# A mixture-of-experts stage on one core: gate and up as three fp32r products with the tokens stationary

**Profiler page.** The page is one execution under the profiler, slowest core; times in us unless marked ns, Lnnn a source line. Parts: engine busy times, 40 slices in busy tenths (PEclk is TensorE's granted clock), DMA queues, the critical chain, the costliest instruction groups (busy, mean ns, idle before and its releaser), DMA issues. The chain is left out here.

```text
span 960.9 us, 13628 instructions
## 1 busy us (share of the span) xinstructions
PE 859.2 (89%) x5240; PEld 749.0 (78%) x5240; DVE 410.5 (43%) x582; ACT 267.5 (28%) x354; POOL 153.8 (16%) x258
## 2 busy tenths in 40 slices
PE   7989999999999999999999879998499999999500
PEld 3468889999999999999999568887488888888300
DVE  1368785482451524424152554655511111111176
ACT  2343322311231322213131323342122222222252
POOL 2023330000000000000000021011223333333131
PEclk9999999999999999999999999999589999999855
DMA  9801215604535141533504347323778999971185
GB/s 339 317 2 67 87 66 181 215 1 129 181 100 172 53 155 47 176 109 96 174 23 176 101 142 277 122 90 141 296 280 318 341 339 337 352 281 60 70 315 185
DMA packets 111134, 166.14 MB, mean 173 GB/s; under 512 B 11911, under 2 KB 83687, under 8 KB 110039
## 3 DMA queue, kind: packets, MB, share of 16 engines
q1 hardware_dynamic: 96471, 138.64, 41.9%
q0 software_dynamic: 10656, 21.53, 5.9%
q10 hardware_dynamic: 3960, 5.33, 1.6%
HBM read 147.94 MB, written 34.40 MB: 190 GB/s over the span
## 5 line engine op out<-in xcount | busy, mean ns | idle before, releaser
L1864 PE MATMUL PS<-hT_hi,w_hi 128*128 128x344 f32 x672 | 146.7, 327 | 0.0
L1864 PE MATMUL PS<-hT_lo,w_hi 128*128 128x344 f32 x672 | 142.7, 320 | 0.0
L1864 PE MATMUL PS<-hT_hi,w_lo 128*128 128x344 f32 x672 | 141.6, 319 | 0.0
L2082 PEld LDWEIGHTS PS<-hgT,wgu 128*128 128x128 f32 x1024 | 122.0, 196 | 16.5 <-issue 13.9
L2082 PE MATMUL PS<-hgT,wgu 128*128 128x128 f32 x1024 | 122.5, 279 | 1.6 <-DVE hgT L1719 1.6
L1864 PEld LDWEIGHTS PS<-hT_hi,w_hi 128*128 128x128 f32 x672 | 112.4, 188 | 3.4 <-issue 3.3
L1864 PEld LDWEIGHTS PS<-hT_lo,w_hi 128*128 128x128 f32 x672 | 113.6, 189 | 0.0
L1864 PEld LDWEIGHTS PS<-hT_hi,w_lo 128*128 128x128 f32 x672 | 111.9, 188 | 0.0
L1719 DVE COPY hgT<-PS 128x512 f32<-128x512 f32 x32 | 22.1, 692 | 164.9 <-PE PS L2075 164.9
L1368 DVE TENSOR_TENSOR w_lo<-wraw,w_hi 128x1024 fp32r<-128x1024 f32 x28 | 34.2, 1222 | 84.7 <-ACT w_hi L1052 84.7
L1987 PE MATMUL PS<-wo_hi,mt_hi 128*128 128x512 f32 (+1 forms) x144 | 58.6, 407 | 8.7 <-DVE mt_lo L1525 8.7
(11 more groups left out here) (240 smaller groups left out, 1238.2 us busy)
## 6 DMA issues: line engine op xcount, KB each, us to landing
ada_raw<-in_w_ada_dram SPq DMA_DIRECT2D x16, 1024.0 KB, 7.3
wgu<-in_w_exp_gate_dram SPq DMA_DIRECT2D x32, 512.0 KB, 4.8
wgu<-in_w_exp_up_dram SPq DMA_DIRECT2D x32, 512.0 KB, 10.1
wd<-in_w_exp_down_dram SPq DMA_DIRECT2D x32, 512.0 KB, 10.4
wraw<-in_w_in_dram SPq DMA_DIRECT2D x28, 512.0 KB, 6.9
adaV<-in_w_ada_dram SPq DMA_DIRECT2D x8, 1024.0 KB, 11.1
yg<-expert_outs SPq DMA_DIRECT2D x8, 1024.0 KB, 6.8
merged<-mg POOLq DMA_DIRECT2D x8, 516.0 KB, 2.9
```

What stands on the lines that cost most here:

```text
L1864: mm = pe.matmul(PS[:, REGION[region] + t, 0:THIRD], a[hslot][:, k, :], b[:, k, t * THIRD:(t + 1) * THIRD], start=(k == 0 and j == 0), sto ...
L2082: mm = pe.matmul(PS[:, bank, j * P:(j + 1) * P], wgu_[:, j, k, :], hgt[:, k, :], start=(k == 0), stop=(k == KD - 1))
```

**Old kernel.**

| what | value |
|---|---|
| median of three runs | 959.74 us |
| the profiled execution's own time | 962.58 us |
| its span | 960.9 us |
| TensorE products / weight loads busy | 859.2 us (89%) / 749.0 us (78%) |
| VectorE / ScalarE / GpSimd busy | 410.5 / 267.5 / 153.8 us |
| DMA | 166.14 MB, mean 173 GB/s |
| first gate and up product to the last down product | 700 to 902 us of the span |
| read-back of the answers on the chain of waits | 910 to 948 us |

**Task.**

```python
gate = jnp.einsum("btd,edf->btef", h, w_exp_gate)
up = jnp.einsum("btd,edf->btef", h, w_exp_up)
act = jax.nn.silu(gate) * up * combine[..., None].astype(h.dtype)
return jnp.einsum("btef,efd->btd", act, w_exp_down)
```

**Change tried.** Gate and up are now formed with the tokens stationary, so the product has tokens as rows and 2 x 128 features as columns. Each operand is split into a high part rounded to fp32r and the rest (low): ScalarE makes `wgu_hi` and `hgT_hi`, VectorE `wgu_lo` (in place of the raw weights) and `hgT_lo`; three products (high x high, low x high, high x low) for each of eight k make 24 of 256 columns. The activation has tokens as rows, so TensorE turns it once (128 x 128) and VectorE copies it before down. TensorE turns the rows of expert n+1 ahead of gate and up of expert n, where it did so behind them. GpSimd's scatter stands six experts behind the gathers in place of four. Experts 3 to 7 are loaded in one go as soon as the output projection is done, without the waits for the list and the first gather. The product of G2b with g_post2 moves from behind the loop to ahead of it.

```diff
@@ -315,19 +316,29 @@
 
         spare = Place(nc, spare_at, big.at)
         first, second = Place(nc, keep.end, keep.end + 4 * KD * D), Place(nc, ada_at, ada_at + 4 * KD * D)
-        wgu, wd = [], []
+        wgu, wgu_lo, wd = [], [], []
         for i in range(RING):
             at = spare if i in (0, 2) else Place(nc, big.at, big.at + 12 * D) if i == 1 else first if i < 6 else second
+            here = at.at
             wgu.append(at(f"wgu{i}", [P, 2, KD, FE], F32))
+            wgu_lo.append(Place(nc, here, at.at)(f"wgu_lo{i}", [P, 2, KD, FE], F32R))
             wd.append(wd0 if i == 0 else wd2 if i == 2 else (second if i == 5 else at)(f"wd{i}", [P, D], F32))
         e = Place(nc, xw_at, xw_at + 8 * D)
         hg = [e(f"hg{i}", [P, D], F32) for i in range(2)]
         e = Place(nc, moe_at, END)
         hg += [e(f"hg{i}", [P, D], F32) for i in range(2, HG)]
-        hgT = [e(f"hgT{i}", [P, KD, P], F32) for i in range(2)]
+        hgT = Place(nc, e.at, END)("hgT", [P, KD, P], F32)
+        hgT_hi = [e(f"hgT_hi{i}", [P, KD, P], F32R) for i in range(2)]
+        hgT_lo = [second("hgT_lo0", [P, KD, P], F32R), e("hgT_lo1", [P, KD, P], F32R)]
         ysb = e("ysb", [P, 2, D], F32)
-        sil = e("sil", [P, 2, P], F32)
+
+        assert e.at <= wd_at
+        e = Place(nc, c_at, c_end)
+        sil = e("sil", [P, P], F32)
+        act_rows = e("act_rows", [P, 2, FE], F32)
         actT = e("actT", [P, 2, P], F32)
+
+        wgu_hi = [Place(nc, mt_at + i * 8 * D, spare_at)(f"wgu_hi{i}", [P, 2, KD, FE], F32R) for i in range(2)]
         g_post2 = Place(nc, spare_at - 8 * D, spare_at)("g_post2", [P, D], F32)
 
         e = Place(nc, keep.end, big.at)
...
@@ -721,13 +736,11 @@
                 load_expert(n)
 
 
-            sp.wait_ge(list_made, 3)
             load_gate_up(6, 6)
-            sp.wait_ge(hg_in[0], 16)
             load_down(6, 6)
             load_gate_up(RING - 1, RING - 1)
+            load_down(RING - 1, RING - 1)
             load_gate_up(RING, 0)
-            load_down(RING - 1, RING - 1)
 
             def load_step(n, s, uses, looped):
 
...
@@ -935,7 +948,7 @@
                                         ysb[:, s % 2, :], None,
                                         bounds_check=2 * TOK - 1, oob_is_err=False).then_inc(eo_out[s % 2], 16)
 
-            LAG = 4
+            LAG = 6
 
             def e_step(n, s, oct_, looped):
                 if looped or n < NE:
...
@@ -1205,12 +1218,17 @@
             act.wait_ge(h2_out[0], 16 * 5)
             act.wait_ge(h2_out[1], 16 * 4)
 
-            def turned_b(n, s):
+            def weights_high(n, s, oct_):
+                act.wait_ge(we_in[s], oct_ * 48 + 48)
+                wait(act, gu_mm, n - 1)
+                act.activation(wgu_hi[s % 2][:, :, :, :], wgu[s][:, :, :, :], ACT.Copy).then_inc(wgu_hi_made, 1)
+
+            def rows_high(n, s):
                 par = s % 2
                 act.wait_ge(hg_tr, n + 1)
                 wait(act, gu_mm, n - 1)
-                act.activation(hgT[par][:, 4:8, :].rearrange("p k n -> p (k n)"), PS[:, 1, :], ACT.Copy
-                               ).then_inc(hgT_b, 1)
+                act.activation(hgT_hi[par][:, :, :].rearrange("p k n -> p (k n)"), banks(0, 2), ACT.Copy
+                               ).then_inc(hgT_hi_made, 1)
 
             def store_e(n, s, uses):
                 par = s % 2
...
@@ -1222,15 +1240,22 @@
             def e_step(n, s, oct_, looped):
                 par = s % 2
                 if looped or n + 1 < NE:
-                    turned_b(n + 1, s + 1)
+                    rows_high(n + 1, s + 1)
                 if looped or n < NE:
                     act.wait_ge(gu_mm, n + 1)
-                    wait(act, act_made, n - 1)
-                    act.activation(sil[:, par, :], PS[:, 2 + par, 0:P], ACT.Silu).then_inc(silu_made, 1)
+                    wait(act, act_made, n)
+                    act.activation(sil[:, :], PS[:, 2 + par, 0:FE], ACT.Silu).then_inc(silu_made, 1)
+                if looped or n + 2 < NE:
+                    weights_high(n + 2, (s + 2) % RING, oct_ + (s + 2) // RING)
                 if looped or n >= 1:
                     store_e(n - 1, s + 1, oct_ * (RING // 2) + (s - 1) // 2)
 
-            turned_b(0, 0)
+            act.wait_ge(y_mm, NQ)
+            act.wait_ge(ht_lo_made, 2 * NQ)
+            weights_high(0, 0, 0)
+            act.wait_ge(rows_made, 6)
+            weights_high(1, 1, 0)
+            rows_high(0, 0)
             run_steps(act, e_step, 0, NE + 1, RING, NE - RING, RING)
 
             act.wait_ge(cnt_made, 2)
...
@@ -1712,30 +1737,46 @@
             dve.tensor_copy(most_u[:, :], most[:, :]).then_inc(cnt_made, 1)
 
 
-            def turned_a(n, s):
-                par = s % 2
-                dve.wait_ge(hg_tr, n + 1)
-                wait(dve, gu_mm, n - 1)
-                dve.tensor_copy(hgT[par][:, 0:4, :].rearrange("p k n -> p (k n)"), PS[:, 0, :]).then_inc(hgT_a, 1)
-
-            def e_step(n, s, oct_, looped):
-                par = s % 2
-                if looped or n + 1 < NE:
-                    turned_a(n + 1, s + 1)
-                dve.wait_ge(silu_made, n + 1)
-
-                wait(dve, down_mm, n - 1)
-                dve.tensor_tensor(actT[:, par, :], PS[:, 2 + par, P:2 * P], sil[:, par, :], ALU.mult
-                                  ).then_inc(act_made, 1)
-
-            turned_a(0, 0)
-            run_steps(dve, e_step, 0, NE, RING, NE - RING, RING)
-
-
             dve.wait_ge(more_rows_in, 16 * 5)
             dve.tensor_tensor(G2b[:, :], G2b[:, :], g_post2[:, :], ALU.mult).then_inc(rows_made, 1)
             dve.tensor_tensor(rws[0:NS, R_G2], rws[0:NS, R_G2], g_post2[0:NS, :], ALU.mult).then_inc(rows_made, 1)
             dve.wait_ge(rows_made, 6)
+
+            def weights_low(n, s):
+                dve.wait_ge(wgu_hi_made, n + 1)
+                dve.tensor_tensor(wgu_lo[s][:, :, :, :], wgu[s][:, :, :, :], wgu_hi[s % 2][:, :, :, :].bitcast(F32),
+                                  ALU.subtract).then_inc(wgu_lo_made, 1)
+
+            def rows_low(n, s):
+                par = s % 2
+                dve.wait_ge(hgT_hi_made, n + 1)
+                wait(dve, gu_mm, n - 1)
+                dve.tensor_tensor(hgT_lo[par][:, :, :].rearrange("p k n -> p (k n)"), banks(0, 2),
+                                  hgT_hi[par][:, :, :].rearrange("p k n -> p (k n)").bitcast(F32),
+                                  ALU.subtract).then_inc(hgT_lo_made, 1)
+
+            def act_turned(n, par):
+                dve.wait_ge(act_tr, n + 1)
+                wait(dve, down_mm, n - 1)
+                dve.tensor_copy(actT[:, par, :], PS[:, 4, par * P:(par + 1) * P]).then_inc(actT_made, 1)
+
+            def e_step(n, s, oct_, looped):
+                par = s % 2
+                if looped or n >= 1:
+                    act_turned(n - 1, 1 - par)
+                if looped or n + 1 < NE:
+                    weights_low(n + 1, (s + 1) % RING)
+                    rows_low(n + 1, s + 1)
+                if looped or n < NE:
+                    dve.wait_ge(silu_made, n + 1)
+
+                    wait(dve, act_tr, n - 1)
+                    dve.tensor_tensor(act_rows[:, par, :], PS[:, 2 + par, FE:2 * FE], sil[:, :], ALU.mult
+                                      ).then_inc(act_made, 1)
+
+            weights_low(0, 0)
+            rows_low(0, 0)
+            run_steps(dve, e_step, 0, NE + 1, RING, NE - RING, RING)
 
             fullest = dve.value_load(most_u[0:1, 0:1], min_val=0, max_val=TOK)
             with dve.If(fullest > P):
...
@@ -2069,13 +2110,22 @@
             def turn_in(n, s, uses):
                 par = s % HG
                 pe.wait_ge(hg_in[par], uses * 16 + 16)
-                wait(pe, hgT_a, n)
-                wait(pe, hgT_b, n)
+                wait(pe, hgT_lo_made, n)
                 for k in range(KD):
                     mm = pe.transpose(banks(0, 2)[:, k * P:(k + 1) * P], every(hg[par][:, :], k), ident[:, :])
                 mm.then_inc(hg_tr, 1)
 
-            def gate_up(hgt, wgu_, bank):
+            def gate_up(par, s):
+
+                n = 0
+                for k in range(KD):
+                    for a, b in ((hgT_hi[par], wgu_hi[par]), (hgT_lo[par], wgu_hi[par]), (hgT_hi[par], wgu_lo[s])):
+                        mm = pe.matmul(PS[:, 2 + par, 0:2 * FE], a[:, k, :], b[:, :, k, :],
+                                       start=(n == 0), stop=(n == 3 * KD - 1))
+                        n += 1
+                return mm
+
+            def gate_up_one(hgt, wgu_, bank):
 
                 for j in range(2):
                     for k in range(KD):
...
@@ -2085,7 +2135,7 @@
 
             def down(n, s):
                 par, slot = s % 2, s % RING
-                pe.wait_ge(act_made, n + 1)
+                pe.wait_ge(actT_made, n + 1)
                 wait(pe, ysb_made, n)
                 for half in range(2):
```

(35 more changed lines are left out.)

**Effect.** The kernel now needs 1.2% less time.

The changed kernel takes 947.74 us (median of four runs, 946.14 to 950.83) against 959.06 us for the kernel before; the ratio is 0.9879, with a 95% interval of 0.9859 to 0.9900. It is 1.2% faster. (A ratio sets undisturbed runs beside undisturbed runs of the kernel before in the same series, while a median is of all runs, so the ratio need not be the quotient of two medians.) The profiled executions span 960.9 us before and 949.2 us after; the second is the slowest of the four (950.83 us).

What follows compares the result with a forecast made beforehand. The prediction took TensorE to bound the kernel from the first expert's gather to the end of the last answer. Its sum was 959.7 - 15 + 4 = 949 us, between 942 and 959, with 0.82 for faster.

Steps and rivals of the forecast that it cites:

- the products: Gate and up in the expert step: 24 fp32r products of 256 columns at about 121 ns, 2.9 us, 0.65 us less.
- the splits stay beside TensorE: Expert loop: splitting rows and weights gives ScalarE 4.3 us and VectorE 4.2 us per expert, both under the 5.7 us step.
- what the forecast feared most: Expert loop: the two splitting engines, handing over through waits, need 6.5 us a step; kernel about 972 us; slower given 0.12.
- The answers' later place gives nothing, since TensorE hardly waits for rows: Expert loop: queuing the answers later behind the gathers was claimed to save nothing.
- The ring of eight, now full at the start, hides that: Expert loop: weight ring covers 368 GB/s needed against 352 of the best slice; TensorE gains about 0.3 us an expert on loads.
- the start: First gather: five experts loading at once (7.9 MB, 22 us) and rows split on two engines in turn lose 2 to 4 us.
- the end: End of the kernel: the activation's turn and copy add about 0.7 us.
- The steps' saving: Expert loop: a step falls from 6.18 to about 5.7 us, so 31 steps save 15 us.

**Why the prediction was right in the sum and wrong in three of its steps.**

**The main cause.** Forecast were 949 us, measured are 947.7. The kernel is 1.2% faster because two parts work together and neither works alone. The three fp32r products shorten TensorE's step from 6.18 to 5.59 us, and the answers queued later let the rows arrive in time for it. The kernel before with only the moves of the transfers (loads at once, answers later) took 962.8 us (ratio 1.0047). The changed kernel without these moves, so with its products, its splits and the earlier turn of the rows alone, took 958.9 us (ratio 1.0017). Both together took 947.7 us (0.9879), and the changed kernel with nothing but the answers put back from six to four behind lost all of it (961.2 us, ratio 1.0003).

**Right: the products.** The forecast drew a line through 344 and 512 columns and read 121 ns at 256. Measured are 120 ns, 2.88 us for 24, against 3.57 us for the 16 plain float32 products. (The trace shows three products of 344 columns in 0.48 us, where the forecast took 0.475; with 0.48 the line gives 124 ns.) The step was forecast at 5.7 us and is 5.59 us where nothing else interferes: eight turns 0.89, products 2.88, down 1.72, and 0.10 for the turn of the activation.

The Trainium skill, "FP8 and Floating Point Precision", section "TensorE Precision Notes", says that true float32 takes four passes through the array. By that rule 16 products of 128 columns cost as much as 16 single passes of 512. The trace agrees: they took 3.57 us, 223 ns each, and a 512-column fp32r product took 229 ns.

**Right: the splits stay beside TensorE.** Forecast were 4.3 us of ScalarE and 4.2 us of VectorE an expert. In the trace it is 1.91 + 1.02 + 1.03 + 0.28 = 4.24 and 2.29 + 1.22 + 0.29 + 0.28 = 4.08 us. With thinner weight loads and all splits in place every step was 5.59 us, so what the forecast feared most, 6.5 us a step because the two splitting engines wait for each other, did not come.

**Wrong: "The answers' later place gives nothing, since TensorE hardly waits for rows".** It was true of the kernel before, where TensorE waits for rows once, 6.3 us at the start. It was false of the changed one, which asks for rows earlier (the turn stands ahead of gate and up) and more often. With answers four experts behind the gathers, the gather of expert n+5 waits behind the answer of expert n, rows land 8 us after the issue, and the loop takes 18.5 us or more for three experts, 6.18 us each, against the 5.59 us that TensorE needs. The step read who waits for whom in the old order of work, and did not work out the time around the loop in the new one. In the kernel before the rows were there 3.6 us before TensorE turned them, so its loop needed, as an estimate, about 15 us for three experts and would have fitted under 3 x 5.59 = 16.8 us; the changed kernel's earlier turn adds 2.89 us of gate and up to it. By this estimate it is the earlier turn, and not the shorter step alone, that makes the later answers worth 13 us. No run has the turn put back alone, so this isn't shown.

**Wrong: "The ring of eight, now full at the start, hides that".** The forecast had seen that 2.1 MB in 5.7 us is more than the DMA engines move, and counted on the ring of weights. The weights were not what suffered first. Answers share the engines, landed in 8.4 us (7.0 before), and are buffered two deep; and an index tile for gather n is free only when answer n-8 has landed, which with six behind was issued two queue places earlier. That made 13 of the steps 6.00 us on average. A kernel with an eighth of each down weight loaded from the ninth expert on (most of each down product is then of older weights) ran all steps at 5.59 us and took 943.4 us, so with answers six behind the full weight traffic costs about 4 us. With answers five behind the middle ran free at 355 GB/s and the weights ran out near the end instead; that kernel took 946.2 us, inside the spread of the changed one.

Full engines alone are not the cause, though. With experts 6 and 7 loaded as before and answers six behind, one execution ran at 5.59 us a step and 357 GB/s, with the engines at 98%, until 797 us, while the slow stretch of the changed kernel had 94 to 95%. In both executions the slow stretch began in the same way. GpSimd's wait for an index tile pushed a gather into VectorE's subtraction, its issue took 2.99 us (2.86 in the other) in place of 1.03, and from then on most answers were issued 0.30 us behind the end of a gather's issue and landed in about 9 us. With answers five behind and with thin loads no issue between 720 and 860 us took more than 1.5 us. That the stretched issue tips the loop over is argued from these traces; no run tests it.

The Trainium skill, "DMA: Bandwidth & Descriptors", section "Queues, rings and completion order", says that each DMA engine goes round its queues packet by packet. By that rule weight packets slow the answers although they stand in another queue. The runs fit it in part: the same answers landed in 5.4 us with less weight traffic and in 8.4 us with all of it, but in 7.5 us with all of it and answers five behind.

**Right in size, of no use: the start.** Forecast was a loss of 2 to 4 us; from the first gather's issue to the first SiLU it was 2.3 us (19.0 against 16.7). The gather's landing alone, 8.03 us against 4.38, is 3.7 us more; other terms of opposite sign hide part of it. But with experts 6 and 7 loaded as before the first gather landed in 5.1 us and the kernel still took 947.8 us.

**Wrong: the end.** Forecast were 0.7 us more for the activation's turn and copy; behind the last SiLU the profiled execution took 1.0 us less. From the last SiLU to the start of the last answer's transfer it is 6.76 us in both kernels, so turn and copy add nothing; the last answer landed in 3.21 us against 3.88, and the rest are read-backs that landed sooner.

The sum came out well because errors cancelled, which was luck. The steps' saving was put at 15 us and would be 188.1 - 171.5 = 16.6 us undisturbed; 6.1 us of it went to the late answers, which the forecast left out, so 10.5 us stayed. Start and end were put at 4 us of loss and were 2.3 - 1.0 = 1.3 us. And 2.5 us of the difference between the two profiled executions lie ahead of the first gather, in code that is the same: 10.5 - 1.3 + 2.5 = 11.7 us.

**What to carry to other kernels.**

When the bound engine gets faster or its work changes order, go round every loop that passes through a queue in program order (compute, answer, next gather, landing, compute again), divide its time by the experts that pass in it and compare that with the new step. Here one move of the turn took a loop from about 5.0 us an expert (an estimate) to 6.18, while the step fell to 5.59. Do the same for each buffer that a transfer must release, with the landing time of busy DMA engines. And test parts of a change together as well as alone: here each part alone looked worthless or slightly harmful.

**What the runs showed of the hardware that was not expected.**

A copy of two columns on GpSimd, 0.19 us otherwise, lasted as long as VectorE's subtraction that it fell into. The subtraction at 744.11 us ended at 746.40 and the copy begun at 745.31 at 746.44; a copy at 750.31 us took 1.73 us, to 752.04, beside a subtraction that ended at 751.99. Issues of gathers do the same. This one began inside a subtraction (ended at 735.22 us) and ended at 736.13, 0.9 us behind it; alone it takes 1.03 us:

```profile
732.93 2.29 DVE L1747 TENSOR_TENSOR wgu_lo<-wgu,wgu_hi 128x2048 fp32r<-128x2048 f32 x1
...
733.14 2.99 POOL L940 DMA_INDIRECT hg<-h,idx  x1 [0.88 <-POOL idx L935]
```

Another, at 712.13 us, took 2.44 us and also ended 0.9 us behind a subtraction (at 713.68). Copies and issues both stand in the loop of the answers. The Trainium skill, "GPSIMD Engine Reference", section "8. Key points", says that GpSimd shares its SBUF interfaces with VectorE and names two SBUF inputs as a case of contention; this subtraction has two, and the trace agrees with it.

The DMA engines held 355 GB/s at a 98% share for 40 us with weights, gathers and answers mixed, against 335 GB/s at 94% when TensorE was waiting in between.

With answers four behind, TensorE once waited 2.77 us for rows in the middle of the loop. Its granted clock had been 1.00 and was 0.56 over the 3.5 us that followed (a mean between the levels of 1.2 and 2.4 GHz): eight turns took 1.97 us in place of 1.15 and 24 products 3.38 in place of 2.89.
